# Two-layer DiT block on eight cores: adaptive scale by rows, narrow gate unit, later modulation sums

## The edit

It does five things. The scale vectors are made as two rows (`mrow`): the two columns of the silu stand still and 256 columns of weights at a time stream past, ScalarE copies the row out, and a product with the identity turns each 128 of it back into columns. The gate unit is split and multiplied with its 32 used columns only, in buffers of its own (`gwh`, `gwl`), so unit 2 can be split before units 0 and 1 are multiplied. The late sums of slot 0 and slot 2 move behind: none before slot 3, five a slot to slot 9, four in slot 10, and ten (in two buffers of their own, `mstg`) in slots 11 to 14; 49 instead of 52 come before the chain over the chunks and 31 in it. The gates' running sums are asked of TensorE in slot 3 instead of slot 2. In the preparation the direction mask is one VectorE operation instead of two on GpSimd, the first inversion is dealt out in smaller pieces over slots 14 to 16, and a v unit's store is issued in the next slot. Some small edge masks of the first stage are merged.

```diff
+        stage = lambda n: mstg[n % 2] if LATE0 <= n < LATE1 else (astg if n < LATE0 else astc)[n % NSTG]
         def late_load(eng, n):
-            need(eng, a_used, n - NSTG + 1)
-            eng.dma_start((astg if n < LATE0 else astc)[n % NSTG][:, :], ada_t[KT + n]).then_inc(a_loaded[n % NSTG], 16)
+            need(eng, a_used, max(n - 1, LATE0) if LATE0 <= n < LATE1 else n - NSTG + 1)
+            eng.dma_start(stage(n)[:, :], ada_t[KT + n]).then_inc(a_loaded[n % NSTG], 16)
...
         def cut_hi(act, u):
             act.wait_ge(w_loaded[u % 2], 16 * (u // 2 + 1))
-            need(act, p_made, 3 * (u - 1))
-            act.activation(wh[u % 2][:, :], wraw[u % 2][:, :], ACT.Copy).then_inc(w_hi, 1)
+            if u > 2:
+                act.wait_ge(p_made, 3 * (u - 1))
+            act.activation(wh[u % 2][:, :] if u else narrow(gwh), wide_cut(wraw[u % 2], u), ACT.Copy).then_inc(w_hi, 1)
...
-            if (v, i) == (2, 2):
+            if (v, i) == (3, 1):
                 pe.wait_ge(g_dve, G_GU)
...
         def proj_first_pe(pe):
-                        for n, (wt, lo) in enumerate(((wh, 0), (wh, 1), (wl, 0))):
+                        for n, (wt, lo) in enumerate(((gwh, 0), (gwh, 1), (gwl, 0)) if v == 0 else ((wh[1], 0), (wh[1], 1), (wl[1], 0))):
                             x = (pxlv if lo else pxhv)[:, k, o:o + w]
-                            mm = pe.matmul(bank(3 * v + i, w), wt[v][:, k * P:(k + 1) * P], x, start=k == 0 and n == 0, stop=k == KT - 1 and n == 2)
+                            m = P if v else G0
+                            mm = pe.matmul(ps[0:m, (3 * v + i) * HALF:(3 * v + i) * HALF + w], wt[:, k * m:(k + 1) * m], x, start=k == 0 and n == 0, stop=k == KT - 1 and n == 2)
...
         def mask_dve(dve, u):
             if u in U_S:
                 j = U_S.index(u)
                 m = dirm[j % 2][:, :]
-                dve.wait_ge(dir_made, 2 * j + 2)
+                dve.wait_ge(s_["g_masked"], u - 1)
+                dve.scalar_tensor_tensor(m, cst(K_SD), sc(C_DIRU + 2 * j + 1), cst(K_SF), ALU.mult, ALU.add).then_inc(dir_made, 1)
+                dve.wait_ge(dir_made, j + 1)
...
-        late_slot = lambda v: range(0, KT) if v == 0 else range(KT + 5 * (v - 2), min(KT + 5 * (v - 1), LATE0)) if 2 <= v < 11 else range(0)
-        LATE_N = [1, 1, 2, 2, 0, 1, 1, 2, 3, 4, 4, 3, 1, 1, 2]
+        LATE_V = [0, 0, 0, 5, 5, 5, 5, 5, 5, 5, 4, 3, 3, 2, 2, 0, 0, 0]
+        late_slot = lambda v: range(sum(LATE_V[:v]), sum(LATE_V[:v + 1]))
+        LATE_N = [1, 1, 2, 2, 0, 1, 1, 2, 4, 5, 5, 3, 1, 1, 2]
-        INV_SLOT = {14: (0, 10), 15: (10, 22), 16: (22, BLK + 1)}
+        INV_SLOT = {(14, 1): (0, 3), (14, 2): (3, 8), (15, 0): (8, 12), (15, 1): (12, 16), (15, 2): (16, 21), (16, 0): (21, 25), (16, 1): (25, 29), (16, 2): (29, BLK + 1)}
...
         def _(sp):
-            load_unit(sp, 0)
-            load_unit(sp, 1)
             for i in range(KT // 2):
+                if i == 2:
+                    load_unit(sp, 0)
+                    load_unit(sp, 1)
                 sp.dma_start(adac[i][:, :].rearrange("p (h k c) -> p h k c", h=2, k=4),
-                             ada_c[:, :, :, 2 * P * i:2 * P * (i + 1)].rearrange("h k p c -> p h k c")).then_inc(adac_loaded[i // 2], 16)
+                             ada_c[:, :, :, 2 * P * i:2 * P * (i + 1)].rearrange("h k p c -> p h k c")).then_inc(adac_loaded[i], 16)
...
         def _(act):
+            def row_copy(i):
+                act.wait_ge(ada_rows, i + 1)
+                act.activation(mrow[:, 2 * P * i:2 * P * (i + 1)], ps[0:2, (3 + i % 3) * HALF:(3 + i % 3) * HALF + 2 * P], ACT.Copy).then_inc(ada_copied, 1)
+            row_copy(0)
+            row_copy(1)
             for k in range(KT + 1):
...
+                if k == 0:
+                    row_copy(2)
+                    row_copy(3)
...
+            cut_hi(act, 2)
...
         def _(pe):
-            for m in range(KT):
-                pe.wait_ge(adac_loaded[m // 4], 32)
-                for k in range(KT):
-                    o = k * 2 * P + (m % 2) * P
-                    mm = pe.matmul(ps[:, (6 + m // 4) * HALF + 2 * (m % 4):(6 + m // 4) * HALF + 2 * (m % 4) + 2], adac[m // 2][:, o:o + P], sc(C_SILU + 2 * k, 2),
-                                   start=k == 0, stop=k == KT - 1)
-                if m % 4 == 3:
-                    mm.then_inc(ada_made, 1)
+            def rows(i):
+                pe.wait_ge(adac_loaded[i], 16)
+                if i == 3:
+                    pe.wait_ge(ada_copied, 1)
+                for k in range(KT):
+                    mm = pe.matmul(ps[0:2, (3 + i % 3) * HALF:(3 + i % 3) * HALF + 2 * P], sc(C_SILU + 2 * k, 2), adac[i][:, 2 * P * k:2 * P * (k + 1)], start=k == 0, stop=k == KT - 1)
+                mm.then_inc(ada_rows, 1)
+            def columns(i):
+                pe.wait_ge(ada_copied, i + 1)
+                for m in (2 * i, 2 * i + 1):
+                    o = (7 - i // 2) * HALF + 2 * (m % 4)
+                    mm = pe.matmul(ps[:, o:o + 2], mrow[:, m * P:(m + 1) * P], ident[0:2, 0:2], start=True, stop=True)
+                if i % 2:
+                    mm.then_inc(ada_made, 1)
+            for i in range(KT // 2):
+                rows(i)
+                if i % 2:
+                    columns(i - 1)
+                    columns(i)
             proj_first_pe(pe)
```

More of the change, by code:

```diff
@@ L136 @@
 NLATE = 10 * KT
-LATE0 = KT + 44
+LATE0, LATE1 = 39, 49
 NSTG = 4
@@ L235, in build @@
         adac = [sb(f"adac{i}", 2 * D, a + 8 * KB * o) for i, (a, o) in enumerate([(at + 2 * KT * TC, o) for at in (px_at, half_at) for o in range(2)])]
-        assert 16 * KB <= 2 * KT * TC and 20 * KB <= 2 * KT * TC
+        mrow = sb("mrow", D, px_at + 2 * KT * TC + 16 * KB, parts=2)
+        assert 20 * KB <= 2 * KT * TC
+        G0 = 32
+        gw_at = ny_end + 3 * 4 * TC
+        gwh, gwl = sb("gates_hi", KT * G0, gw_at, F32R), sb("gates_lo", KT * G0, gw_at + 4 * KT * G0, F32R)
         xsv = xs[:, :].rearrange("p (k t) -> p k t", k=KT)
@@ L260, in build @@
         qkt = nt[1]
+        mstg = [sb(f"mstg{i}", D, put.at + 4 * BW * (3 + i)) for i in range(2)]
         blk, inv, invt, blkb, invb = (put(n, BW) for n in ("blk", "inv", "invt", "blkb", "invb"))
@@ L342, in build @@
         small_loaded, const_loaded, rows_loaded = sem("small_loaded"), sem("const_loaded"), sem("rows_loaded")
-        x_loaded, ada_loaded, adac_loaded = ([sem(f"{n}{i}") for i in range(m)] for n, m in (("x_loaded", KT // 2), ("ada_loaded", 3), ("adac_loaded", 2)))
+        x_loaded, ada_loaded, adac_loaded = ([sem(f"{n}{i}") for i in range(m)] for n, m in (("x_loaded", KT // 2), ("ada_loaded", 3), ("adac_loaded", KT // 2)))
         x_copied, x_turned = sem("x_copied"), sem("x_turned")
@@ L346, in build @@
             "squares", "summed", "rstd", "sums_read", "scaled", "modulated", "masked", "hi", "cut", "window"))
-        ada_silu, ada_made, mods_self, mods_done = (sem(x) for x in ("ada_silu", "ada_made", "mods_self", "mods_done"))
+        ada_silu, ada_made, ada_rows, ada_copied, mods_self, mods_done = (sem(x) for x in ("ada_silu", "ada_made", "ada_rows", "ada_copied", "mods_self", "mods_done"))
         w_loaded = [sem(f"w_loaded{i}") for i in range(2)]
@@ L370, in load_unit @@
             sp.dma_start(wraw[u % 2][:, :], w_units[u]).then_inc(w_loaded[u % 2], 16)
+        wide_cut = lambda t, u: t[:, :] if u else t[:, :].rearrange("p (k c) -> p k c", k=KT)[:, :, 0:G0]
+        narrow = lambda t: t[:, :].rearrange("p (k c) -> p k c", k=KT)
         def cut_hi(act, u):
             act.wait_ge(w_loaded[u % 2], 16 * (u // 2 + 1))
-            need(act, p_made, 3 * (u - 1))
-            act.activation(wh[u % 2][:, :], wraw[u % 2][:, :], ACT.Copy).then_inc(w_hi, 1)
+            if u > 2:
+                act.wait_ge(p_made, 3 * (u - 1))
+            act.activation(wh[u % 2][:, :] if u else narrow(gwh), wide_cut(wraw[u % 2], u), ACT.Copy).then_inc(w_hi, 1)
         def cut_lo(eng, u):
             eng.wait_ge(w_hi, u + 1)
-            eng.tensor_tensor(wl[u % 2][:, :], wraw[u % 2][:, :], wh[u % 2][:, :].bitcast(F32), ALU.subtract).then_inc(w_lo, 1)
+            hi, lo = (wh[u % 2][:, :], wl[u % 2][:, :]) if u else (narrow(gwh), narrow(gwl))
+            eng.tensor_tensor(lo, wide_cut(wraw[u % 2], u), hi.bitcast(F32), ALU.subtract).then_inc(w_lo, 1)
+        stage = lambda n: mstg[n % 2] if LATE0 <= n < LATE1 else (astg if n < LATE0 else astc)[n % NSTG]
         def late_load(eng, n):
-            need(eng, a_used, n - NSTG + 1)
-            eng.dma_start((astg if n < LATE0 else astc)[n % NSTG][:, :], ada_t[KT + n]).then_inc(a_loaded[n % NSTG], 16)
+            need(eng, a_used, max(n - 1, LATE0) if LATE0 <= n < LATE1 else n - NSTG + 1)
+            eng.dma_start(stage(n)[:, :], ada_t[KT + n]).then_inc(a_loaded[n % NSTG], 16)
         def late_dve(dve, n):
             dve.wait_ge(a_loaded[n % NSTG], 16 * (n // NSTG + 1))
-            t = (astg if n < LATE0 else astc)[n % NSTG]
```

(85 more changed lines are left out.)

## The program it belongs to

```python
m = jax.nn.silu(cond) @ w + b            # adaptive modulation: 6 vectors of D for a layer,
sh1, sc1, gt1, sh2, sc2, gt2 = split(m)  # for the latents (c) and for the context (c_ctx)
hin = rms_norm(h, norm_mix_w) * (1.0 + sc1) + sh1     # before the first mixer
p = hin @ w_in                           # [q | k | v | output gate | beta_f, beta_b, a_f, a_b]
qkv = silu(dw_conv(p[..., :3 * D], conv_w))
beta, g = sigmoid(..), -exp(a_log) * softplus(..)     # 32 gate columns of p
# chunked delta rule: per chunk of 128 positions and head,
# T = strict(beta * k k^T * decay) + I, to be inverted; then the scan over chunks
h = h + gt1 * y;  h = h + gt2 * conv_ffn(rms_norm(h, w) * (1.0 + sc2) + sh2, ..)
```

## Where the time went without the edit

| | before |
|---|---|
| time, median of 2 | 1141.85 us |
| the profiled execution's own time | 1141.39 us |
| its span on the slowest core (core 7) | 1139.5 us |
| spans of the eight cores | 1106.8 to 1139.5 us |
| PE busy | 990.8 us (87%) |
| DVE busy | 660.5 us (58%) |
| ACT busy | 441.8 us (39%) |
| chain that ended last | PE 58%, DVE 15%, DMA 12%, SPq 9%, issue 4%, ACT 3% |

### Profiler output for the unedited kernel

The page is one execution under the profiler, slowest core; times in us unless marked ns, Lnnn a source line. Parts: engine busy times, 40 slices in busy tenths (PEclk is TensorE's granted clock), DMA queues, the critical chain, the costliest instruction groups (busy, mean ns, idle before and its releaser), DMA issues.

```text
span 1139.5 us, 15961 instructions; the slowest of 8 cores (1106.8 to 1139.5 us)
## 1 busy us (share of the span) xinstructions
PE 990.8 (87%) x6238; PEld 934.5 (82%) x6238; DVE 660.5 (58%) x1181; ACT 441.8 (39%) x840; POOL 93.6 (8%) x99
## 2 busy tenths in 40 slices
PE   2799599999979768965989995997799999599998
PEld 1398588888968767955989995996799999599998
DVE  3956998888745387995888985743222310622210
ACT  2445256667436624215666674632111110211100
POOL 1200102121213300101001000000000000000000
PEclk9859688888888877878999998998788888888888
DMA  9904465857296659897766677755986439457633
GB/s 282 324 12 134 144 184 199 248 175 241 96 242 210 184 185 259 294 264 172 189 172 197 202 221 228 217 171 164 346 276 227 174 110 343 175 186 247 196 111 112
DMA packets 147122, 231.15 MB, mean 203 GB/s; under 512 B 51631, under 2 KB 103975, under 8 KB 144999
## 3 DMA queue, kind: packets, MB, share of 16 engines
q1 hardware_dynamic: 144743, 221.74, 62.8%
q10 hardware_dynamic: 2304, 8.39, 2.3%
HBM read 204.70 MB, written 25.39 MB: 202 GB/s over the span
## 4 chain that ended last, share of the span: by engine, by line
PE 58%; DVE 15%; DMA 12%; SPq 9%; issue 4%; ACT 3%; POOL 0%; DVEq 0%; ACTq 0%; POOLq 0%
PE ps L508 14%; PE ps L1151 9%; PE ps L1155 9%; PE ps L1164 8%; SPq L728 3%; PE ps L1628 2%; DMA adac<-ada_c_in 2%; PE ps L518 2%; DMA decay<-gc_scratch 2%; PE ps L1654 2%; PE ps L780 1%; PE ps L953 1%; DMA invt_scratch<-invt 1%; SPq L841 1%; DMA invt_scratch<-invtb 1%
## 5 line engine op out<-in xcount | busy, mean ns | idle before, releaser
L508 PE MATMUL ps<-pxh,wh 128*128 128x446 f32 (+1 forms) x360 | 149.2, 415 | 2.1 <-POOL wl L379 2.1
L508 PE MATMUL ps<-pxl,wh 128*128 128x446 f32 (+1 forms) x360 | 140.9, 391 | 0.0
L508 PE MATMUL ps<-pxh,wl 128*128 128x446 f32 (+1 forms) x360 | 140.6, 391 | 0.0
L596 DVE SCALAR_TENSOR_TENSOR acc<-pad,small,acc 128x1332 f32<-128x1332 f32 x64 | 121.0, 1891 | 1.6
L1151 PE MATMUL ps<-wide,wgu 128*128 128x148 f32 (+1 forms) x704 | 107.3, 315 | 9.9 <-DVE wide L1135 9.9
L1151 PEld LDWEIGHTS ps<-wide,wgu 128*128 128x128 f32 x704 | 102.8, 221 | 10.4 <-DVE wide L1135 10.4
L1155 PE MATMUL ps<-wide,wgu 128*128 128x148 f32 (+1 forms) x704 | 104.6, 310 | 0.0
L1155 PEld LDWEIGHTS ps<-wide,wgu 128*128 128x128 f32 x704 | 100.6, 217 | 0.0
L1164 PE MATMUL ps<-hid,wdn 128*128 128x148 f32 (+1 forms) x704 | 96.0, 307 | 1.0 <-issue 1.0
L1164 PEld LDWEIGHTS ps<-hid,wdn 128*128 128x128 f32 x704 | 95.6, 214 | 1.4 <-issue 1.4
L1194 DVE TENSOR_SCALAR facc<-fpad,small 128x148 f32<-128x148 f32 (+1 forms) x44 | 12.8, 292 | 139.1 <-ACT fpad L1174 139.1
(11 more groups left out here) (250 smaller groups left out, 1773.9 us busy)
## 6 DMA issues: line engine op xcount, KB each, us to landing
wgu<-w_units_in SPq DMA_DIRECT2D x49, 1024.0 KB, 5.8
astg<-ada_t_in SPq DMA_DIRECT2D x52, 512.0 KB, 6.5
wdn<-w_down_in SPq DMA_DIRECT2D x16, 1408.0 KB, 8.7
k<-k_scratch SPq DMA_DIRECT2D x30, 512.0 KB, 6.1
astc<-ada_t_in SPq DMA_DIRECT2D x28, 512.0 KB, 9.1
wraw<-w_units_in SPq DMA_DIRECT2D x17, 512.0 KB, 8.0
wqb<-w_units_in ACTq DMA_DIRECT2D x16, 512.0 KB, 8.1
decay<-gc_scratch SPq DMA_DIRECT2D x15, 512.0 KB, 7.2
```

The source lines that it names most:

```text
L508: mm = pe.matmul(out, wt[v % 2][:, k * P:(k + 1) * P], x, start=k == 0 and n == 0, stop=k == KT - 1 and n == 2)
L596: ins = dve.scalar_tensor_tensor(a[:, :], p_[:, j:j + CV], conv_tap(kv, h, j), a[:, :], ALU.mult, ALU.add)
```

## Forecast, written ahead of the run

It took the scale vectors to bound the first stage and the gates to bound it again later. Gains of 11, 11 and perhaps 1 or 2 us, less 1, made about 22 to 23 us: 1119 us, range 1107 to 1133.

## Timing with the edit

Run time went up by 1.7%.

The changed kernel took 1166.28 us (median of 12 runs, 1156.9 to 1207.66) against 1143.54 us (10 runs) before: the ratio is 1.0168, 95% interval [1.0126, 1.0209]. It is slower, by less than 2% and clear of noise. The ratio leaves disturbed runs of either kernel out, which is why it is smaller than that of the two medians. On a second chip, beside the experiments, the same kernel measured 1.0125 [1.0062, 1.0187].

A forecast was written before the change was run, and what follows sets the result against it.

The forecast's parts named there:

- The scale vectors made as rows: First stage: 64 records of 256 columns take about 14.5 us at a high clock, where TensorE spent 26.25 us before.
- The last tile cut at 90 us: First stage: modulation begins about 7 us earlier, so the last tile is cut at about 90 us instead of 99.03.
- Unit 2 at 104 us: Projection: unit 2, decided by the loads, starts at 104 us instead of 115.2, a gain of 11.
- The gates' idle stretch of 10.9 us: TensorE's idle time up to 137.9 us: gates begun ahead of the late sums are ready, gaining 11 us.
- a warmer clock behind it: After the gates' idle stretch: a warmer TensorE clock gives perhaps 1 or 2 us.
- A net loss of 1 us for the ten late sums in the preparation: Preparation: ten late sums and their 5 MB, against finer dealing of the inversion and shorter mask path, lose 1 us.
- The rival that I named for a slower kernel: Preparation: late tiles delay k and decay loads, in-order queues pass it on; over 25 us, 1150 us; slower given 0.04.

## Looking back

### Why the prediction was wrong

I had forecast 1119 us (1107 to 1133), a gain of 22 to 23 us; the change cost 1.7%, some 19 us (0.0168 of 1143.5).

The main cause of the measured outcome is where the late modulation sums were put. Ten of them were moved into the preparation, with two tiles between them, and two links of the chain got five with four tiles; there their loads hold SyncE's in-order queue, and in the preparation their bytes come on top. With those places alone altered (all early sums before the preparation, at most four in a link) the kernel took 1088.45 us, 0.9876 of the kernel before, where the changed kernel was at 1.0125 and 1.0168. That the places cost the time is shown by this; how much of the preparation's loss is the waits and how much the bytes is known only roughly.

- The scale vectors made as rows, with an expected 14.5 us for their products: right. I put 64 records of 256 columns at 14.5 us at the high clock; they took two times 7.07 us, and the granted clock there was 1.00 where the column form had 0.50. TensorE was about as busy in both stretches (7.00 of 7.00 us before, 6.00 of 7.00 us after), so the profile's busy share alone does not say which level is granted. The Trainium skill, page "TensorE: Matmul & The Clock Gate", section "Part 1: The HAM clock gate (the "warmup" mystery)", says that a monitor sets the clock by how busy the array has lately been; the two levels of this case agree with the page's two.
- The last tile cut at 90 us instead of 99.03: right, SyncE's queue, which waits for it, went on at 89.89 us. Unit 2 at 104 us instead of 115.2, a gain of 11: right, 104.6 us on core 5, where it had been 116.9.
- The gates' idle stretch of 10.9 us gone: right; TensorE was idle 2.4 us between 103 and 136 us. The 1 or 2 us for a warmer clock behind it were a guess, and no run singles them out (granted clock of that stage on core 5: 0.84 before, 0.86 after). In sum the projection of the k units ended 19.7 us earlier in the median of the cores and 23.7 us on core 5, where these terms add to 23 or 24.
- A net loss of 1 us for the ten late sums in the preparation, set against finer dealing of the inversion and a shorter mask path: wrong, and the first of the two steps that failed. The preparation went from 158.1 to 182.8 us. Without sums there it took 161.5 us; without their ten loads, but with the ten sums still done by VectorE, 163.8 us. The sums' own time was nearly free, as I had counted it; I had weighed 5 MB against the finer dealing of other work, and not asked in which queue the loads wait and for what. In the changed kernel the third k tile is asked for 24.0 us after the first two instead of 8.5, since five late loads, which must wait for two tiles, stand ahead of it. With the loads cut to an eighth of their bytes and their waits kept, the preparation took 173.4 us, so about half of the loss goes with the bytes and about half with the waits that stayed, the queue's and VectorE's for the tiles; with VectorE's wait alone taken away the preparation still took 182.4 us. The kernel with small loads as a whole was no faster (1.0204), and its slowest core, with the queue held 17.1 us at the start, needed 188.3 us for the preparation.
- The chain over the chunks had no term in my sum at all: the second step that failed. It went from 321.3 to 337.6 us. The diff showed it: three sums more, and links with five sums over four tiles. With no link above four it took 329.8 us. The other 8 us against before were not taken apart; with three sums more in the chain, VectorE still waited 9.3 us longer for their tiles (27.7 against 18.4 us on core 5).
- The rival that I named for a slower kernel, with 1150 us, was that the late tiles delay the k and decay loads and the in-order queues pass it on, at more than 25 us. That mechanism is a large part of what happened, with 24.7 us in the preparation. By itself that would have been about 5 us more than the first stage gained; the chain's 16.3 us made it a clear loss: 24.7 and 16.3 less 19.7 are 21 us, beside the measured 19. I had given slower by over 2% a chance of 0.04 and within 2% one of 0.46; the result is within 2%, but it is a loss, and my whole range lay on the side of a gain.

The Trainium skill, page "DMA: Bandwidth & Descriptors", section "Queues, rings and completion order", says that on each DMA engine the descriptors of a ring are consumed in ring order. This case's trace agrees: in the kernel with an eighth of the bytes, a late tile of only 64 KB, issued at 283.88 us behind five tiles of 512 KB on the same queue, released VectorE at 296.21 us, 12.3 us later, while the median of such tiles took 1.9 us.

### What to carry to other kernels

Work that is moved into "idle" time brings its loads along: before moving it, count the tiles that it has against the loads that it puts in a row, and look at what stands behind those loads in the issuing engine's queue. In this chain a ring of four tiles served four uses in a link, and the fifth waited for loads that stood behind a later link's inputs. When a wait is taken away and another of the same length comes up, as the decay tiles' did here, look for a cause upstream of both.

### What the runs showed of the hardware

- The same kernel took 1143.5 us at a granted clock of 0.857 to 0.879 on one chip and 1098 to 1104 us at 0.90 to 0.93 on others: 4% between chips, more than the whole change. Only ratios on one chip can be compared.
- Products with a two-column right side (128x2) ran at a granted clock of 0.50 for 26 us; the same sums with two columns standing still and 256 streaming ran at 1.00.
- In the two kernels that keep the ten loads but form the ten sums from the silu row, the chain took 343 us instead of 337, though nothing in it was altered; with the loads left out as well it took 336.7 us. The granted clock from 440 to 770 us was lower there on most cores (in the kernel with small loads 0.84 to 0.87 on six cores, 0.91 to 0.93 in the changed kernel on the other chip), but the two do not go together core by core: the reason stays open.
